# Expert gate and up matrices loaded in two parts by contraction rows, each part with its own signal

## The chip, the cores and the metric

The kernel runs on one core of a Trainium2 chip. The metric is the device time of one execution in microseconds (us). The core has five engines that run their own instruction streams and meet at semaphores: TensorE (PE in the rows), VectorE (DVE), ScalarE (ACT), GpSimd (POOL) and SyncE (SP). Transfers are issued by an engine's queue and carried by 16 DMA engines.

## The reference, cut to what matters

A layer of three token mixers runs first, then a mixture of experts over 576 tokens. Only the experts matter here. There are 32 of them, each token goes to two, and each has three float32 matrices:

```python
D_MODEL = 1024
D_EXPERT = D_MODEL // 2
N_EXPERTS = N_EXPERT_GROUPS * EXPERTS_PER_GROUP   # 4 * 8
...
    def run_block(args):
        xb, e = args
        return (jax.nn.silu(xb @ w_eg[e]) * (xb @ w_eu[e])) @ w_ed[e]
```

Gate (`w_eg`) and up (`w_eu`) are 1024 x 512, down (`w_ed`) is 512 x 1024, so each matrix has 2 MB. The sum over a row of `xb @ w_eg[e]` runs over the 1024 contraction rows.

## The kernel before, in words

The experts are worked in 16 pairs (expert i and expert i + 16, 64 token slots each), all of them, whatever the routing. For pair i TensorE runs this order (`expert_pair`, from line 1048): transposes of the gathered tokens (L1058), six pieces of the previous pair's scatter (L1026, L1027), the gate products and then the up products (both L1073), two scatter pieces, transposes of the hidden values (L1080), two scatter pieces, and the down products (L1093) in two halves. Gate and up are 32 records each in the trace: 8 contraction tiles k by 2 experts j, two records to a matmul. VectorE adds the scatter pieces into `h` (L2005), ScalarE and VectorE make the hidden values.

The weights come through SyncE's queue alone. `load` (L632) waits until the buffer is free and issues two transfers, one per expert of the pair, each 128 partitions by 16 KB: contraction rows 8p to 8p+7 of a matrix lie in partition p, so a partition's 16 KB are one contiguous piece of memory, and tile k of the products is the k-th of those eight rows. Gate has two buffers (`w_g[turn]`), up and down have one each. The loop on SyncE (L664) issues in this order for each i:

```python
load("gate", i + 2, i + 2, i + 2 + EPAIRS, turn)    # waits for gate_done of pair i
load("up", i + 1, i + 1, i + 1 + EPAIRS)            # waits for up_done of pair i
load("down", i + 1, i + 1, i + 1 + EPAIRS)          # waits for down_b of pair i
```

`gate_done`, `up_done` and `down_b` are raised by TensorE after the last product that reads the buffer. TensorE in turn waits for `wg_in`, `wu_in` or `wd_in` to count both transfers of the pair before its first product. GpSimd gathers the next pair's tokens (128 rows of 4 KB) through a queue of its own. After the last pair come the last scatter, a final norm and the output.

Pairs are numbered 0 to 15 in the text; up(i) is the up matrix load of pair i.

Of the kernel before, what the change touches and what calls it, by code (L numbers as in the profile page):

```python
# [34 lines left out]
KD = D // P  # L35
# [225 lines left out]
def trunk_and_experts(nc, a, o):  # L261

    ctx = ExitStack()
    with ctx:
# [6 lines left out]
        def sem(name):  # L271
            return ctx.enter_context(nc.semaphore(name))
# [6 lines left out]
        def take(n):  # L279
            cut[0] += n  # L280
            assert cut[0] <= ARENA, cut[0]
            return cut[0] - n

        def at(off, *dims):
            n = 1
            for d in dims:
                n *= d
            v = arena[:, off:off + n]
            if len(dims) == 2:
                v = v.rearrange("p (a b) -> p a b", a=dims[0])  # L290
            if len(dims) == 3:
                v = v.rearrange("p (a b c) -> p a b c", a=dims[0], b=dims[1])
            return v
# [127 lines left out]
        w_u = at(wexp_off + 8192, 2 * KD, DE)  # L421
        w_d = at(wexp_off + 16384, 2 * (DE // P), D)
# [32 lines left out]
        rank, first, expert, blk_no, place, col, side, is_over, div = (at(take(2 * NT), 2, NT) for _ in range(9))  # L455
# [12 lines left out]
        w_g = [at(wexp_off, 2 * KD, DE), at(take(2 * KD * DE), 2 * KD, DE)]  # L468
# [82 lines left out]
        S = {n: sem(n) for n in names}  # L551
        x_in = [sem(f"x_in{t}") for t in range(NT)]
        wg_in = [sem(f"wg_in{s}") for s in range(2)]
        ko_out = [sem(f"ko_out{s}") for s in range(2)]
        u2_out = [sem(f"u2_out{s}") for s in range(2)]
        unit_in = [sem(f"unit_in{s}") for s in range(NSLOT)]

        unit_in += [sem("out_in")] * NSLOT

        def drained(n):  # L560
# [32 lines left out]
        def _(sp):  # L593
# [8 lines left out]
            for u, unit in enumerate(UNITS):  # L602
# [19 lines left out]
                if unit[0] == "branch":  # L622
                    src = a["w_branch_out"][0, unit[1] * W:(unit[1] + 1) * W, 256 * unit[2]:256 * unit[2] + 256]
                    dst = (raw4 if unit[1] else ring4)[SLOT[u]]
                else:
                    w = a[{"in": "w_in", "gate": "w_gate", "out": "w_out"}[unit[0]]]
                    src = w[0, :, unit[1]:unit[1] + P]
                    dst = raw[SLOT[u]]
# [3 lines left out]
            def load(kind, i, first, second, turn=0):  # L632

                name, dst, used, before, arrived = {
                    "gate": ("w_expert_gate", w_g[turn], "gate_done", 2, wg_in[turn]),
                    "up": ("w_expert_up", w_u, "up_done", 1, S["wu_in"]),
                    "down": ("w_expert_down", w_d, "down_b", 1, S["wd_in"])}[kind]
                if i is not None:
                    sp.wait_ge(S[used], i - before + 1)
                k = (DE if kind == "down" else D) // P  # L640
                for j, w in enumerate((first, second)):
                    half = dst[:, k * j:k * (j + 1), :].rearrange("p k f -> p (k f)").unsqueeze(1)
                    sp.dma_start(half, expert_w(name, w)).then_inc(arrived, 16)

            def expert_w(name, e):

                return a[name][0].rearrange("e (p k) f -> p e (k f)", p=P)[:, bass.ds(e, 1), :]
# [3 lines left out]
            sp.wait_ge(S["so_out"], 32)  # L651
            sp.wait_ge(S["tl_out"], 16 * 6)
            load("gate", None, 0, EPAIRS)

            sp.wait_ge(S["pj_full"], NITEM)

            for s in range(2):
                sp.wait_ge(u2_out[s], 16 * ((NT + 1 - s) // 2))
            load("up", None, 0, EPAIRS)
            load("down", None, 0, EPAIRS)  # L660

            sp.wait_ge(S["xg_in"], 16)
            load("gate", None, 1, 1 + EPAIRS, 1)
            with sp.Fori(0, EPAIRS // 2 - 1) as ii:  # L664
                for turn in range(2):
                    i = 2 * ii + turn
# [16 lines left out]
            for t, (o0, n) in enumerate(TT):  # L683
                sp.wait_ge(S["fin_r"], t + 1)
                dst = o["y_p"][0, o0:o0 + n, :] if t < NT - 1 else o["y_s"][0]
# [9 lines left out]
        def _(pe):  # L695
# [314 lines left out]
            def scatter(i, parts, behind=True):  # L1010

                for k in parts:
                    q, t = divmod(k, NT)
                    o0, n = TT[t]
                    if k == 0:
                        pe.wait_ge(S["hot_r"], i + 1)
                        if behind:
                            pe.wait_ge(S["sc_r"], 2 * NT * i)
                    if k == 3:
                        pe.wait_ge(S["yl_r"], 2 * i + 2)  # L1020
                    pe.wait_ge(S["yl_r"], 2 * i + q + 1)
                    if k >= NBANK:
                        pe.wait_ge(S["sc_r"], 2 * NT * i + k - NBANK + 1)
                    bank = add_bank(k)
                    half = slice(q * 512, (q + 1) * 512)
                    pe.matmul(bank[0:n, :], slot_hot[:, o0:o0 + n], y_high[:, half], start=True, stop=False)  # L1026
                    pe.matmul(bank[0:n, :], slot_hot[:, o0:o0 + n], y_rest[:, half], start=False, stop=True  # L1027
                              ).then_inc(S["sc_ps"], 1)
# [19 lines left out]
            def expert_pair(i, turn, before=True, over=None, first=False):  # L1048
                mix = before and over is None
                pe.wait_ge(S["xg_in"], (i + 1) * 16)  # L1050
                if before:

                    pe.wait_ge(S["hidt_r"], i)
                else:
                    pe.wait_ge(S["routed"], 3)
                for k in range(KD):
                    z = oa if k < KD // 2 else ms
                    m = pe.transpose(z[:, (k % 4) * P:(k % 4 + 1) * P],  # L1058
                                     xg.rearrange("s (p k) -> s k p", k=KD)[:, k, :], ident)
                m.then_inc(S["xt2_ps"], 1)  # L1060
                if mix:
                    scatter(i - 1, range(6), not first)
                pe.wait_ge(S["xt2_a"], i + 1)
                pe.wait_ge(S["xt2_d"], i + 1)
                par, n_turn = turn
                for b, (w, done) in enumerate(((w_g[par], "gate_done"), (w_u, "up_done"))):
                    if b == 0:
                        pe.wait_ge(wg_in[par], (n_turn + 1) * 32)
                    else:
                        pe.wait_ge(S["wu_in"], (i + 1) * 32)  # L1070
                    for k in range(KD):
                        for j in range(2):
                            m = pe.matmul(za[j * BLK:(j + 1) * BLK, b, :], xT[:, k, j * BLK:(j + 1) * BLK],  # L1073
                                          w[:, j * KD + k, :], start=k == 0, stop=k == KD - 1)
                    m.then_inc(S[done], 1)
                if mix:
                    scatter(i - 1, (6, 7))
                pe.wait_ge(S["hid_r"], i + 1)
                for k in range(DE // P):
                    m = pe.transpose(oa[:, k * P:(k + 1) * P],  # L1080
                                     hid.rearrange("s (p k) -> s k p", k=DE // P)[:, k, :], ident)
                m.then_inc(S["hidt_ps"], 1)
                if mix:
                    scatter(i - 1, (8, 9))
                    pe.wait_ge(S["sc_r"], 2 * NT * (i - 1) + 8)
                pe.wait_ge(S["hidt_r"], i + 1)
                pe.wait_ge(S["wd_in"], (i + 1) * 32)
                for q, done in enumerate(("down_a", "down_b")):
                    if before:
                        pe.wait_ge(S["yl_r"], 2 * i + q - 1)  # L1090
                    for k in range(DE // P):
                        for j in range(2):
                            m = pe.matmul(zb[j * BLK:(j + 1) * BLK, q, :], hidT[:, k, j * BLK:(j + 1) * BLK],  # L1093
                                          w_d[:, j * (DE // P) + k, q * 512:(q + 1) * 512],
                                          start=k == 0, stop=k == DE // P - 1)
                    m.then_inc(S[done], 1)
# [35 lines left out]
            ranks()  # L1132
            table()
            expert_pair(0, (0, 0), before=False)
            expert_pair(1, (1, 0), first=True)
            with pe.Fori(1, EPAIRS // 2) as ii:
                expert_pair(2 * ii, (0, ii))
                expert_pair(2 * ii + 1, (1, ii))
# [1220 lines left out]
```

## Time and profile before

| what | value |
|---|---|
| time, median of 3 runs (lowest to highest) | 1258.92 us (1253.73 to 1258.99) |
| time of the profiled execution | 1258.18 us |
| its span, first to last instruction | 1256.1 us |
| mean granted TensorE clock, share of full | 0.961 |
| PE busy | 1140.6 us, 91% of the span |
| expert stage, first gate product to last down product | 759.5 to 1236.3 us |

The profiled execution is 2.1 us longer than its span, and 0.7 us below the median. "Busy" of TensorE in the expert stage and of the DMA engines in the same stage are both near the top of their scales, so the share alone doesn't tell which of them sets the pace.

### The profile page before, as it was taken

To read this page: it belongs to the slowest core of one execution; us is meant where nothing else is said; L and a number is where in the kernel's file an instruction comes from. 1 tells how busy PE (TensorE), PEld (TensorE's weight loads), DVE (VectorE), ACT (ScalarE), POOL (GpSimd) and SP (SyncE) were. 2 spreads that over 40 slices of the span, in tenths; PEclk is the share of its full clock that TensorE was granted. 3 is DMA by queue.
4 is the path that set the end of the run, shared out by engine and by line. 5 is a ranking of instruction groups with operands and counts; after the bars stand their busy time and mean duration, and the time that the engine had idled before them with its cause. 6 is when DMAs were issued, how large, how long until landed. Compare 5 with 4: busy or idle time off the path is not lost.

```text
span 1256.1 us, 16972 instructions
## 1 busy us (share of the span) xinstructions
PE 1140.6 (91%) x6759; PEld 807.6 (64%) x6759; DVE 521.8 (42%) x923; ACT 388.6 (31%) x610; POOL 184.6 (15%) x197
## 2 busy tenths in 40 slices
PE   4899799999999999999999839999999999899995
PEld 3898677877898899999989834433333333333332
DVE  6121466773236565543432351433333333333335
ACT  5312566666556444433421101111111110111113
POOL 7000011101123346542300010000000000000000
PEclk9999899999999999999998958999999999999998
DMA  8264433243221212135271078999999999999982
GB/s 182 56 107 81 88 47 55 43 47 46 50 69 51 84 53 68 60 88 140 85 261 50 34 308 361 426 427 425 427 429 426 430 424 429 428 429 427 426 351 77
DMA packets 96391, 266.77 MB, mean 212 GB/s; under 512 B 4156, under 2 KB 77080, under 8 KB 84040
## 3 DMA queue, kind: packets, MB, share of 16 engines
q1 hardware_dynamic: 89744, 250.36, 56.4%
q0 software_dynamic: 3456, 10.25, 2.2%
q10 hardware_dynamic: 3128, 5.29, 1.2%
q8 instruction: 44, 0.72, 0.2%
q14 instruction: 19, 0.16, 0.0%
HBM read 258.24 MB, written 7.64 MB: 212 GB/s over the span
## 4 chain that ended last, share of the span: by engine, by line
PE 57%; DMA 26%; DVE 8%; ACT 5%; issue 3%; SPq 0%; POOL 0%; DVEq 0%; POOLq 0%
DMA arena<-in_w_expert_up 23%; PE za L1073 12%; PE pj L723 10%; PE pj L725 10%; PE pj L724 10%; DMA ring<-in_w_in 3%; PE pj L750 2%; PE zb L1093 2%; DVE arena L1669 1%; DVE arena L1668 1%; PE zb L848 1%; PE ms L1006 1%; ACT arena L1284 1%; PE zb L846 1%; ACT arena L1286 1%
## 5 line engine op out<-in xcount | busy, mean ns | idle before, releaser
L1073 PE MATMUL za<-arena 128*64 128x512 f32 x1024 | 237.7, 620 | 22.7 <-DMA arena<-in_w_expert_up 21.8
L723 PE MATMUL pj<-u_high_r,ring_r 128*128 128x288 f32 x768 | 237.1, 309 | 9.7 <-DVE ring_r L1552 4.8
L724 PE MATMUL pj<-u_rest_r,ring_r 128*128 128x288 f32 x768 | 227.8, 297 | 0.0
L725 PE MATMUL pj<-u_high_r,ring_r 128*128 128x288 f32 x768 | 227.7, 297 | 0.0
L1073 PEld LDWEIGHTS za<-arena 128*64 128x64 f32 x1024 | 74.1, 142 | 178.0 <-issue 143.6
L723 PEld LDWEIGHTS pj<-u_high_r,ring_r 128*128 128x128 f32 x768 | 145.9, 190 | 17.7 <-issue 10.9
L724 PEld LDWEIGHTS pj<-u_rest_r,ring_r 128*128 128x128 f32 x768 | 146.0, 190 | 2.2 <-issue 1.0
L725 PEld LDWEIGHTS pj<-u_high_r,ring_r 128*128 128x128 f32 x768 | 145.7, 190 | 0.0
L1552 DVE TENSOR_TENSOR ring_r<-ring,ring_r 128x1024 fp32r<-128x1024 f32 x68 | 85.7, 1267 | 124.0 <-ACT ring_r L1172 123.9
L1093 PE MATMUL zb<-arena 128*64 128x512 f32 x512 | 113.4, 595 | 4.3 <-DVE arena L2005 3.0
L1093 PEld LDWEIGHTS zb<-arena 128*64 128x64 f32 x512 | 35.9, 137 | 74.7 <-issue 73.4
L1172 ACT ACTIVATE ring_r<-ring 128x1024 fp32r<-128x1024 f32 x68 | 70.7, 1051 | 41.2 <-DMA ring<-in_w_in 35.4
L2315 POOL COPY arena<-arena 128x1 int32 (+1 forms) x16 | 3.5, 217 | 422.8 <-PE ms L1058 402.9
L2043 DVE SCALAR_TENSOR_TENSOR y_rest<-zb,arena,y_high 128x512 fp32r<-128x512 f32 x32 | 24.0, 751 | 96.4 <-ACT y_high L1445 96.4
L2033 DVE SCALAR_TENSOR_TENSOR arena<-arena,za 128x512 f32<-128x512 f32 x16 | 11.0, 688 | 124.8 <-PE za L1073 124.8
L2005 DVE TENSOR_TENSOR arena<-arena,pj 128x512 f32<-128x512 f32 (+1 forms) x96 | 61.3, 678 | 2.9 <-PE zb L1027 1.0
L1435 ACT ACTIVATE arena<-oa 128x512 f32<-128x512 f32 x16 | 9.6, 598 | 160.9 <-PE oa L1080 160.9
L1252 ACT ACTIVATE arena<-pj,arena 128x288 f32<-128x288 f32 x48 | 23.9, 499 | 107.1 <-PE pj L725 106.9
L1445 ACT ACTIVATE y_high<-zb,arena 128x512 fp32r<-128x512 f32 x32 | 22.0, 687 | 110.6 <-PE zb L1093 110.6
L1433 ACT ACTIVATE arena<-za 128x512 f32<-128x512 f32 x16 | 9.6, 597 | 150.3 <-PE za L1073 150.3
L2029 DVE SCALAR_TENSOR_TENSOR arena<-arena,za 128x512 f32<-128x512 f32 x16 | 11.0, 689 | 100.8 <-ACT arena L1433 100.8
L723 PE MATMUL pj<-ring_r,u_high_r 128*128 128x256 f32 (+1 forms) x160 | 47.5, 297 | 2.8 <-ACT arena L1218 2.8
(424 smaller groups left out, 2034.9 us busy)
## 6 DMA issues: line engine op xcount, KB each, us to landing
arena<-in_w_expert_gate SPq DMA_DIRECT2D x32, 2048.0 KB, 17.0
arena<-in_w_expert_up SPq DMA_DIRECT2D x32, 2048.0 KB, 17.5
arena<-in_w_expert_down SPq DMA_DIRECT2D x32, 2048.0 KB, 18.4
ring<-in_w_in SPq DMA_DIRECT2D x32, 512.0 KB, 8.6
ring<-in_w_gate SPq DMA_DIRECT2D x24, 512.0 KB, 4.2
arena<-in_x_prompt SPq DMA_DIRECT2D x8, 512.0 KB, 6.5
ring<-in_w_branch_out SPq DMA_DIRECT2D x8, 512.0 KB, 3.4
arena<-in_w_branch_out SPq DMA_DIRECT2D x4, 512.0 KB, 3.4
```

The costliest lines, as they stand in the source:

```text
L723: pe.matmul(out, left[0], right[0], start=k == 0, stop=False)
L724: pe.matmul(out, left[0], right[1], start=False, stop=False)
L725: return pe.matmul(out, left[1], right[0], start=False, stop=k == last - 1)
L750: m = pe.matmul(bank[:, 0:HALF], ring4[s][:, k, m_cols], oAT[:, k, cols], start=k == 0, stop=k == WT - 1)
L1073: m = pe.matmul(za[j * BLK:(j + 1) * BLK, b, :], xT[:, k, j * BLK:(j + 1) * BLK], w[:, j * KD + k, :], start=k == 0, stop=k == KD - 1)
L1093: m = pe.matmul(zb[j * BLK:(j + 1) * BLK, q, :], hidT[:, k, j * BLK:(j + 1) * BLK], w_d[:, j * (DE // P) + k, q * 512:(q + 1) * 512], star ...
L1172: act.activation(high_r[s], raw[s], ACT.Copy).then_inc(S["high_r"], 1)
L1252: m = act.activation(gsb[k % 2], bank[:, 0:HALF], ACT.Tanh, scale=0.5, bias=cpar[:, j:j + 1])
L1445: act.activation(y_high[:, half], zb[:, q, :], ACT.Copy, scale=weight_now).then_inc(S["yh_r"], 1)
L1552: dve.tensor_tensor(rest_r[s], raw[s], high_r[s], ALU.subtract).then_inc(S["rest_r"], 1)
L2005: dve.tensor_tensor(v, v, add_bank(k)[0:n, :], ALU.add).then_inc(S["sc_r"], 1)
L2043: dve.scalar_tensor_tensor(out=y_rest[:, half], in0=zb[:, q, :], scalar=weight_now, in1=y_high[:, half], op0=ALU.mult, op1=ALU.subtract).t ...
```

## The change

Each gate and up matrix is loaded in two parts: contraction tiles 0 to 3 of both experts, then tiles 4 to 7 of both experts. Each part is a transfer of 128 partitions by 8 KB, and the two parts raise different semaphores. TensorE waits for the first part before tile 0 and for the second before tile 4. The semaphores of the second parts are ones that were used once earlier in the kernel (and stand at 16, hence `MORE`). Down stays as it was. The buffers and the points at which they are freed are as before.

```diff
+        wg_more, wu_more = (S["kp_in"], S["vp_in"]), S["gmix_in"]
+        MORE = 16
...
-                    "gate": ("w_expert_gate", w_g[turn], "gate_done", 2, wg_in[turn]),
-                    "up": ("w_expert_up", w_u, "up_done", 1, S["wu_in"]),
-                    "down": ("w_expert_down", w_d, "down_b", 1, S["wd_in"])}[kind]
+                    "gate": ("w_expert_gate", w_g[turn], "gate_done", 2, (wg_in[turn], wg_more[turn])),
+                    "up": ("w_expert_up", w_u, "up_done", 1, (S["wu_in"], wu_more)),
+                    "down": ("w_expert_down", w_d, "down_b", 1, (S["wd_in"],))}[kind]
...
-                for j, w in enumerate((first, second)):
-                    half = dst[:, k * j:k * (j + 1), :].rearrange("p k f -> p (k f)").unsqueeze(1)
-                    sp.dma_start(half, expert_w(name, w)).then_inc(arrived, 16)
+                kp = k // len(arrived)
+                for part, landed in enumerate(arrived):
+                    for j, w in enumerate((first, second)):
+                        lo = k * j + kp * part
+                        piece = dst[:, lo:lo + kp, :]
+                        n = piece.shape[1] * piece.shape[2]
+                        sp.dma_start(piece.rearrange("p k f -> p (k f)").unsqueeze(1),
+                                     expert_w(name, w)[:, :, n * part:n * (part + 1)]).then_inc(landed, 16)
...
                     for k in range(KD):
+                        if k == KD // 2:
+                            if b == 0:
+                                pe.wait_ge(wg_more[par], (n_turn + 1) * 32 + MORE)
+                            else:
+                                pe.wait_ge(wu_more, (i + 1) * 32 + MORE)
```

On SyncE, the second turn of the loop body, before the change (one row per transfer; waits are semaphore names):

```order
L643 ISA [waits gate_done]
L643 DMA arena<-in_w_expert_gate 128x4096
L643 ISA
L643 DMA arena<-in_w_expert_gate 128x4096
L643 DMA arena<-in_w_expert_up 128x4096 [waits up_done]
L643 DMA arena<-in_w_expert_up 128x4096
L643 DMA arena<-in_w_expert_down 128x4096 [waits down_b]
L643 DMA arena<-in_w_expert_down 128x4096
```

The same place on SyncE after the change:

```order
L650 ISA [waits gate_done]
L650 DMA arena<-in_w_expert_gate 128x2048
L650 ISA
L650 DMA arena<-in_w_expert_gate 128x2048
L650 ISA
L650 DMA arena<-in_w_expert_gate 128x2048
L650 ISA
L650 DMA arena<-in_w_expert_gate 128x2048
L650 DMA arena<-in_w_expert_up 128x2048 [waits up_done]
L650 DMA arena<-in_w_expert_up 128x2048 x3
L650 DMA arena<-in_w_expert_down 128x4096 [waits down_b]
L650 DMA arena<-in_w_expert_down 128x4096
```

Gate and up are four transfers of half the width in place of two; the order of the three matrices and what each waits for did not move.

On TensorE, the gate and up products of one pair before the change (za is the PSUM tile of both products):

```order
L1073 MATMUL za<-arena 64x512 [waits wg_in1,xt2_d,xt2_a]
L1073 MATMUL za<-arena 64x512 x15
L1070 REGISTER_ALU
L1073 MATMUL za<-arena 64x512 [waits wu_in]
L1073 MATMUL za<-arena 64x512 x15
```

And after it:

```order
L1086 MATMUL za<-arena 64x512 [waits wg_in1,xt2_d,xt2_a]
L1086 MATMUL za<-arena 64x512 x7
L1086 MATMUL za<-arena 64x512 [waits vp_in]
L1086 MATMUL za<-arena 64x512 x7
L1078 REGISTER_ALU
L1086 MATMUL za<-arena 64x512 [waits wu_in]
L1086 MATMUL za<-arena 64x512 x7
L1084 REGISTER_ALU
L1086 MATMUL za<-arena 64x512 [waits gmix_in]
L1086 MATMUL za<-arena 64x512 x7
```

No product moved; a second wait (`vp_in` here for gate, `gmix_in` for up) stands in the middle of each run of 16. The next wait of TensorE on a load, that of the down products on `wd_in`, stands where it stood.

## Rows read from the trace of the kernel before

**Rows 1.** The page, part 2: 40 equal slices of the span.

```profile
DMA  8264433243221212135271078999999999999982
GB/s 182 56 107 81 88 47 55 43 47 46 50 69 51 84 53 68 60 88 140 85 261 50 34 308 361 426 427 425 427 429 426 430 424 429 428 429 427 426 351 77
```

**Rows 2.** Stretches: length; busy of PE, PEld, DVE, ACT, POOL; PEclk, DMA share, GB/s.

```profile
760.00:770.00 10.00, 10.00 (x44) 3.49 (x42) 0.69 (x1) 0.60 (x1) 0.68 (x1) 0.89 0.88 339
...
823.42:1191.54 368.12, 343.75 (x1537) 136.79 (x1537) 121.35 (x205) 38.15 (x61) 13.80 (x24) 0.97 1.01 427
900.00:910.00 10.00, 10.00 (x48) 4.60 (x46) 5.21 (x9) 1.28 (x2) 1.16 (x2) 1.00 0.99 423
910.00:920.00 10.00, 7.51 (x28) 2.18 (x26) 0.69 (x1) 0.60 (x1) 0.00 (x0) 0.83 1.01 428
...
1220.00:1230.00 10.00, 10.00 (x48) 4.08 (x46) 3.73 (x6) 1.09 (x2) 0.00 (x0) 1.00 0.17 72
```

**Rows 3.** Waits of TensorE from 780 to 1240 us: total, times, longest.

```profile
PE za L1073 <- DMA arena<-in_w_expert_up: 21.8, 13, 2.5
...
PE zb L1093 <- DMA arena<-in_w_expert_down: 0.6, 1, 0.6
```

**Rows 4.** The chain that ended last, two turns of its repeating part.

```profile
892.71 22.97 DMA arena<-in_w_expert_up
...
915.72 8.81 PE za L1073 x32
...
924.97 21.23 DMA arena<-in_w_expert_up
...
946.24 7.11 PE za L1073 x32
```

**Rows 5.** Timeline of TensorE: up products (L1073) and down products (L1093).

```profile
823.42 7.09 PE L1073 MATMUL za<-arena 128*64 128x512 f32 x32 [0.52 <-DMA arena<-in_w_expert_up]
833.70 7.09 PE L1093 MATMUL zb<-arena 128*64 128x512 f32 x32 [0.64 <-DMA arena<-in_w_expert_down]
...
915.72 8.78 PE L1073 MATMUL za<-arena 128*64 128x512 f32 x32 [2.49 <-DMA arena<-in_w_expert_up]
...
946.24 7.09 PE L1073 MATMUL za<-arena 128*64 128x512 f32 x32 [1.06 <-DMA arena<-in_w_expert_up]
...
1191.54 7.09 PE L1073 MATMUL za<-arena 128*64 128x512 f32 x32 [1.03 <-DMA arena<-in_w_expert_up]
1201.65 7.09 PE L1093 MATMUL zb<-arena 128*64 128x512 f32 x32 [0.48 <-DVE arena L2005]
```

**Rows 6.** Timeline of SyncE's queue: issue start and length of both transfers.

```profile
902.16 0.81 SPq L643 DMA_DIRECT2D arena<-in_w_expert_down  x2
913.41 0.86 SPq L643 DMA_DIRECT2D arena<-in_w_expert_gate  x2
924.55 0.81 SPq L643 DMA_DIRECT2D arena<-in_w_expert_up  x2
```

**Rows 7.** DMA view, 850 to 1150 us: a load's size, and the gather.

```profile
arena<-in_w_expert_gate SPq DMA_DIRECT2D x20, 2048.0 KB, 18.5
...
arena<-u2d,arena POOLq DMA_INDIRECT x10, 10.9
```

**Rows 8.** The chain's last part: pair 15, from its transposes to its down products.

```profile
1208.74 0.64 PE oa L1058 x4
...
1212.84 13.88 PE za L1073 x64
...
1229.27 7.04 PE zb L1093 x32
```

**Rows 9.** Stretches with 4 KB, 512 B and 16 KB rows; columns as in rows 2.

```profile
3.00:7.00 4.00, 0.00 (x0) 0.00 (x0) 0.15 (x1) 2.50 (x4) 4.00 (x3) 1.00 1.01 390
564.00:569.00 5.00, 5.00 (x40) 5.00 (x39) 1.59 (x2) 1.45 (x2) 0.80 (x1) 1.00 1.11 289
740.00:747.00 7.00, 3.72 (x18) 3.72 (x18) 3.02 (x9) 0.00 (x0) 0.00 (x0) 0.50 1.02 435
```

## The prediction, made before the changed kernel was run

> **What bounds the kernel now.** I read the page's slices first. From slice 25 to slice 37 the DMA engines stand at 9 tenths or more and move 424 to 430 GB/s in every slice [rows 1]; nothing before comes near that for long. So the expert stage is where transfers could be the limit, and the change touches nothing else. The question is whether TensorE or the transfers set its pace, since both are nearly full.
>
> The stretch from the first to the last up product that waited on its load settles it. It runs from 823.42 to 1191.54 us, 12 pairs [rows 5], so a pair takes 368.12 / 12 = 30.68 us. In that time the DMA share is 1.01 and the rate 427 GB/s [rows 2]. A pair needs six loads of 2048 KB plus a gather of 128 rows of 4 KB [rows 7]: 6 x 2.097 + 0.524 = 13.107 MB, and 13.107 MB / 427 GB/s = 30.70 us. The pair's time is its bytes over the rate, with nothing left over.
>
> TensorE needs less. Pair 15 finds all its data in place and runs without waiting for a load: from the end of the down products of pair 14 (1208.74) to the end of its own (1229.27 + 7.04 = 1236.31) it takes 27.57 us [rows 8]. The difference, 3.1 us per pair, is waiting and what follows from it. The waits of TensorE put it on one place, the up load: 21.8 us in 13 waits, against 0.6 us once for the down load [rows 3]. The timeline shows them alternate: 2.49 us, then 1.06 us [rows 5]. After a 2.49 us wait the same 32 records take 8.78 us instead of 7.09 [rows 5], with a granted clock of 0.83 over that stretch against 1.00 in the one before it [rows 2], that is, part of it at the lower of TensorE's two levels, 1.2 instead of 2.4 GHz. So the up load costs TensorE (2.49 + 1.69 + 1.06) / 2 = 2.6 us per pair. It is this that the change addresses.
>
> The chain that ended last repeats two steps: 21 to 23 us of an up load, then 7 to 9 us of up products that free the buffer for the next [rows 4]. It looks as if ending the products sooner would shorten the loop. The issues show why not: when up is issued at 924.55, the gate of 913.41 and the end of the down of 902.16 are still queued [rows 6]. The load itself is 4.19 MB, 9.8 us at 427 GB/s; the other 11 to 13 us of its 21 to 23 are the queue ahead of it. An earlier issue waits longer in that queue and lands at the same time.
>
> **The change, part by part.**
>
> *Earlier start of up.* The first part of up lands 4.9 us before the whole (half of 9.8). TensorE reaches up when gate ends, 2.49 us before 915.72 in one pair and 1.06 us before 946.24 in the next [rows 5]. Both are later than the first part's landing, so up starts there without a wait; four tiles take 3.5 us, and the second part is in by then (2.49 < 3.5). The wait of 21.8 us goes, and so does the 1.69 us of slow products: up ends 1.06 to 4.2 us earlier.
>
> *What is late next.* Behind up stand 2.7 us of scatter and transposes, then the down products, which wait for the down load. That load follows up in the queue: 9.64 us behind it at 435 GB/s [rows 9], and at most 10.28 us, which is where TensorE waited for it once (823.42 to 833.70) [rows 5]. At present the down products start 10.1 us after up's (1191.54 to 1201.65) [rows 5], so the slack is under half a microsecond. What up gains, the down wait takes: about 3.1 us per pair, less where the clock falls after it. Two turns hold 6.2 us, 1.7 of them in slow products, so the waits are some 4.5 us per two pairs and 27 us over 12. Gate waits for nothing now (no row of [rows 3] names it), so its two parts give nothing.
>
> *Throughput.* The bytes are the same and the queue is never empty, so the loop keeps its 30.7 us. The reading that ends it is the landing of down(14), at or before 1201.65; everything after it is TensorE and the vector engines, as before, because pair 15 waits for no load: even the last one, down(15), is in by 1222 or so (the share falls to 0.17 from 1220 on [rows 2]) and is wanted at 1229.27 [rows 8]. At this end the gain is 10.11 - 9.64 = 0.47 us at most; if the wait before down(14) is of the long kind its products are slower by 1.7 us. I take an even chance: -0.25 + 0.85 = **+0.6 us**.
>
> *Smaller rows, more loads.* Each gate or up load becomes two, with rows of 8 KB. From 765 us, where the DMA engines fill (a share of 0.88 from 760 to 770 [rows 2]), to 1201 us are 436 / 30.68 = 14.2 turns, so 57 more loads, each with 8 more rows per DMA engine than there were (128 / 16). No row shows 8 KB rows; the nearest bound the price:
> - Rows of 16 KB alone, without a gather, ran at 435 GB/s [rows 9], where a turn would take 30.13 us. The loop's loss against that is 0.55 us per turn, over 56 rows per engine and turn (6 x 8 and 8 of the gather): 9.8 ns per row at most. 57 x 8 x 9.8 ns = 4.5 us.
> - Rows of 512 B (128 columns of a trunk weight) ran at 289 GB/s [rows 9]: 28.3 ns per row, of which 18.8 ns are its bytes at 435 GB/s. The rest, 9.5 ns, gives 4.3 us.
> - Rows of 4 KB in loads of 512 KB (the input tokens) ran at 390 GB/s [rows 9], 17.4 ns per row over the bytes: 7.9 us. That stretch is the start of the kernel, with small transfers of parameters beside it, so it is the upper end.
> - Below: the cost of a row may lie under the bytes of the next one, then it is 0. A gain isn't excluded by any row either: if deeper queueing brought the loop to 435 GB/s, it is -0.55 x 14.2 = -7.8 us.
> I take half of what the nearest row allows, **+2.2 us**, between nothing and 4.5.
>
> In the Trainium skill, DMA: Bandwidth & Descriptors, section Bandwidth, a rule speaks against the change: loads should have at least 1 MiB, and its table gives 341 GB/s for one load of 1 MB against 425 for 16 MB. The new loads have exactly 1 MiB; by that table, as an estimate, gate and up would move at 341 GB/s and the stage would be some 70 us longer. The trace here doesn't bear that out: with loads queued behind each other, pieces of 512 KB still ran at 390 GB/s [rows 9].
>
> *Issue and waits.* SyncE issues four transfers in place of two: 1.7 us instead of 0.86 [rows 6], while 10 us or more stand in the queue; without that cover it would be 0.86 us per matrix. Behind its issue of gate stands only up, which waits for TensorE anyway. TensorE's two more waits stand inside a run of products; where the data is there, such a wait shows no gap: gate and up of pair 15 run 64 records in 13.88 us, 217 ns each, across one [rows 8]. Cost 0.
>
> **Sum.** 1258.18 (profiled time) + 0.6 + 2.2 = 1261.0 us. The median of the runs shown is 0.7 us above the profiled time, well inside the scatter, so I leave it at 1261.
>
> **The rivals.**
> - *Rows and loads cost what the 4 KB rows paid* (slower): 7.9 us from the same 57 loads, 1258.2 + 0.6 + 7.9 = 1266.7 us. For it: the queue has no spare time, so any cost per row or load shows in full. Against: the 16 KB and 512 B rows agree on about half of it. It decides (over 0.5%, above 1265.2 us) from 14 ns per row. Chance 0.15.
> - *The up chain is the limit after all* (faster): the loop holds some starvation, and up freed 1 to 4 us earlier fills it, up to 435 GB/s: 1258.2 + 0.6 - 7.8 = 1251.0 us. For it: the chain of waits runs through up in every pair [rows 4]. Against: a DMA share of 1.01 over 368 us, and over 11 us queued at each up issue. Chance 0.08.
> - *TensorE becomes the limit*: the wait before down lowers the clock for longer than the one before up does. Its work of 27.57 us plus one slow run of 1.7 us is 29.3 us; it needs another 1.4 us per pair to pass 30.68. All the down products at the lower level cost 7.1 us more, 34.7 us per pair, 1258 + 14 x 4 = 1314 us. Against: after waits as long as these only 1.69 us were lost. Chance 0.02.
> - *The parts land together*, engines drifting so far apart that the first signal comes with the second: then the up wait stays, and so does the time, 1258 to 1262 us. It counts with the forecast.
>
> **How the numbers follow.** The forecast has the remaining 0.75: 1261 us, its own range 1257 to 1264 (prices 0 to 4.5 us, ends -0.5 to +1.7). To leave out no more than 2 in 10 the range reaches to the slower rival and half way to the faster one: 1254 to 1267 us. A measurement of this kernel can tell about 0.5%, 6.3 us, from no change. Faster than 1252.6 us: 0.08. Slower than 1265.2 us: the first and third rival, 0.17. Between: 0.75.
>
> **What would show it.** In the profile after, TensorE's waits on the up load should fall from 21.8 us to under 5, and waits of the down products on the down load rise from 0.6 to 20 to 30 us in a dozen waits. The 8.78 us runs should move from up to down. Twelve pairs should again take 368 to 372 us at a DMA share of 1.0 and 422 to 427 GB/s, with more and smaller packets. If that stretch takes 375 us or more, the price per row was too small; if it takes under 363, the queue was starved before and I misread the share. I am wrong as well if the down products don't wait: then the down load isn't what comes late next.

## The result, and the profile after

The changed kernel takes 1262.1 us in the median of 17 runs (1259.13 to 1265.51), the kernel before 1257.86 us beside it (17 runs). The ratio is 1.0036, 95% interval 1.0024 to 1.0047: 3 to 6 us slower, less than the 0.5% that the prediction called a change. The prediction said 1261 us.

The slices of the page show the expert stage at the same share as in [rows 1] and at a slightly lower rate:

```profile
DMA  8364533243221212135271089999999999999982
GB/s 175 62 107 81 88 46 56 43 47 47 50 69 51 84 52 68 60 88 140 85 266 62 26 315 390 423 423 422 424 425 424 422 424 424 424 424 422 423 351 77
```

Thirteen slices at 424 to 430 have become thirteen at 422 to 425. The stretch view, with columns as in [rows 2], gives the same over the pairs that wait, and one stretch with a low clock:

```profile
830.85:1202.46 371.61, 342.11 (x1536) 138.35 (x1537) 121.08 (x204) 38.04 (x60) 13.84 (x24) 0.97 1.01 423
...
920.00:930.00 10.00, 6.67 (x19) 1.91 (x19) 1.80 (x4) 0.20 (x1) 0.00 (x0) 0.66 1.00 416
```

The waits of TensorE from 780 to 1240 us, which answer to [rows 3]:

```profile
PE zb L1106 <- DMA arena<-in_w_expert_down: 30.7, 12, 3.4
PE zb L1106 <- DVE arena L2018: 0.3, 1, 0.3
PE pj L1034 <- issue: 0.3, 1, 0.3
```

The up load is gone from the list, and the down load has its place. TensorE's timeline shows the down products that answer to [rows 5], the first and the last that waited among them:

```profile
830.85 7.09 PE L1106 MATMUL zb<-arena 128*64 128x512 f32 x32 [1.57 <-DMA arena<-in_w_expert_down]
...
923.83 10.08 PE L1106 MATMUL zb<-arena 128*64 128x512 f32 x32 [3.33 <-DMA arena<-in_w_expert_down]
...
1047.66 7.09 PE L1106 MATMUL zb<-arena 128*64 128x512 f32 x32 [3.35 <-DMA arena<-in_w_expert_down]
...
1202.46 7.09 PE L1106 MATMUL zb<-arena 128*64 128x512 f32 x32 [1.65 <-DMA arena<-in_w_expert_down]
```

From the first to the last of these lie 12 pairs: (1202.46 - 830.85) / 12 = 30.97 us per pair, where it was 30.68. That is 0.29 us in each of 14.2 turns, 4.1 us. The tail adds next to nothing: from the start of pair 14's down products (1202.46) to the end of the span (1257.1) are 54.6 us, against 54.5 from 1201.65 to 1256.1 before. The profiled execution reached its experts 3.0 us earlier than that of before (756.47 against 759.49), in a part that the change doesn't touch, so its own time of 1259.17 us shows only 1 us of the 4. Counted from the first gate product to the end of the span, it is the 4: 500.6 us against 496.6.

SyncE's issues answer to [rows 6]:

```profile
900.00 0.81 SPq L650 DMA_DIRECT2D arena<-in_w_expert_down  x2
911.26 1.91 SPq L650 DMA_DIRECT2D arena<-in_w_expert_gate  x4
917.98 1.77 SPq L650 DMA_DIRECT2D arena<-in_w_expert_up  x4
```

Up is issued 6.7 us after gate, where 11.1 us lay between them in that pair of [rows 6] and 8.1 us in the next: up's products now follow gate's without a wait, so up's buffer is freed sooner after gate's. The change does what it says.

### The profile page after: what moved, and what is told of

The parts are those of the page before. It is cut to its first block, busy times and chain, and to the rows that moved or that the text cites. A ratio compares the mean times of both kernels' runs of the same rounds, so it can differ in the third digit from the quotient of the medians.

```text
span 1257.1 us, 17155 instructions
## 1 busy us (share of the span) xinstructions
PE 1134.2 (90%) x6759; PEld 805.2 (64%) x6759; DVE 521.8 (42%) x923; ACT 388.8 (31%) x610; POOL 184.9 (15%) x197
## 4 chain that ended last, share of the span: by engine, by line
PE 58%; DMA 25%; DVE 8%; ACT 5%; issue 3%; SPq 0%; POOL 0%; DVEq 0%; POOLq 0%
DMA arena<-in_w_expert_down 21%; PE pj L731 10%; PE zb L1106 10%; PE pj L732 10%; PE pj L733 10%; PE za L1086 5%; DMA ring<-in_w_in 3%; PE pj L758 2%; DVE arena L1682 1%; DVE arena L1681 1%; PE zb L856 1%; PE ms L1014 1%; ACT arena L1297 1%; PE zb L854 1%; ACT arena L1299 1%
## 5 line engine op out<-in xcount | busy, mean ns | idle before, releaser
L1086 PE MATMUL za<-arena 128*64 128x512 f32 x1024 | 224.6, 597 | 0.9 <-ACT arena L1443 0.9
L1106 PE MATMUL zb<-arena 128*64 128x512 f32 x512 | 124.1, 641 | 31.8 <-DMA arena<-in_w_expert_down 30.7
L1106 PEld LDWEIGHTS zb<-arena 128*64 128x64 f32 x512 | 38.7, 147 | 110.5 <-issue 109.2
```

## The experiments

Two questions were put to the chip. Is the early start worth nothing because bytes set the pace (theory), or did it give something that the smaller rows hid? And is the loss of 0.29 us per turn paid per row, per load, or for reading the source in steps? Against the kernel before, a turn of the changed kernel has 4 more loads and 32 more rows per DMA engine.

**One load for both experts, rows of 8 KB.** The changed kernel, with one transfer per part:

```diff
+                    if len(arrived) == 2 and not over:
+                        n = kp * dst.shape[2]
+                        both = a[name][0].rearrange("(s e) (p k) f -> p s e (k f)", s=2, p=P)
+                        sp.dma_start(dst.rearrange("p (s k) f -> p s (k f)", s=2)[:, :, n * part:n * (part + 1)].unsqueeze(2),
+                                     both[:, :, bass.ds(first, 1), n * part:n * (part + 1)]).then_inc(landed, 16)
+                        continue
```

> Rows of 8 KB in two parts with two signals, as in the change, but one load carries a part for both experts, so gate and up take two loads each, as many as before the change, instead of four. A turn of the expert loop took 30.68 us before and 30.97 us after the change. If the loss is paid per row (theory), a turn stays at 30.97 us and the time within 1 us of the changed kernel, about 4 us above the kernel before. If it is paid per load (rival), a turn falls back to 30.68 us and the time to that of the kernel before.

Measured: 1263.55 us, ratio to before 1.0051 (1.0034 to 1.0069). The timeline's first and last waiting down products:

```profile
832.00 7.09 PE L1116 MATMUL zb<-arena 128*64 128x512 f32 x32 [1.68 <-DMA arena<-in_w_expert_down]
...
1203.29 9.94 PE L1116 MATMUL zb<-arena 128*64 128x512 f32 x32 [3.33 <-DMA arena<-in_w_expert_down]
```

371.29 / 12 = 30.94 us per turn, with as many loads as before the change. The loss stays, within the 0.03 us between the two traces, so it is not paid per load.

**One load for both experts, rows of 16 KB.** The kernel before, with three loads per pair instead of six:

```diff
+                if not over:
+                    both = a[name][0].rearrange("(s e) (p k) f -> p s e (k f)", s=2, p=P)
+                    sp.dma_start(dst.rearrange("p (s k) f -> p s (k f)", s=2).unsqueeze(2),
+                                 both[:, :, bass.ds(first, 1), :]).then_inc(arrived, 16)
+                    return
```

> The kernel before the change, with one load for both experts of a matrix pair: rows of 16 KB, three loads per pair instead of six, one signal per matrix. If loads cost nothing by themselves (theory: rows do), the time is that of the kernel before, within 1.5 us. If each load costs the 73 ns that the changed kernel's turn gives when it is put down to loads (0.29 us over four more), a turn falls by 0.22 us and the time by 3 us.

Measured: 1258.85 us, ratio 1.0002 (0.9987 to 1.0017). A gain of 3 us would be 0.9976, outside the interval. The up products that waited, the first and the last:

```profile
854.52 8.78 PE L1082 MATMUL za<-arena 128*64 128x512 f32 x32 [2.65 <-DMA arena<-in_w_expert_up]
...
1191.30 7.09 PE L1082 MATMUL za<-arena 128*64 128x512 f32 x32 [0.85 <-DMA arena<-in_w_expert_up]
```

336.78 us for 11 turns, 30.62 each. Half the loads moved the turn by 0.06 us. Even if all of that were put down to loads, it would be 0.02 us each, and the four more loads of the changed kernel would explain 0.08 of its 0.29 us.

**Rows of 4 KB.** The changed kernel with each part in two loads:

```diff
-                for part, landed in enumerate(arrived):
+                per = 2 if len(arrived) == 2 else 1
+                kp //= per
+                for part in range(per * len(arrived)):
+                    landed = arrived[part // per]
```

> The changed kernel with each part cut once more: rows of 4 KB, eight loads per matrix pair of gate or up, two signals as in the change. Against the kernel before, a turn has 96 more rows per DMA engine (4 matrices x 3 x 8) and 12 more loads; the change had 32 and 4, and lost 0.29 us. If the loss grows with either, a turn takes 30.68 + 0.87 = 31.55 us, and the time is 12 us above the kernel before. If rows of 4 KB pay what they paid at the start of the kernel (17.4 ns each over their bytes, 128 per engine and turn), a turn takes 2 us more and the time is 25 to 30 us above it.

Measured: 1272.05 us, ratio 1.0109 (1.0091 to 1.0128), 13 us above before. Its first and last waiting down products:

```profile
835.13 7.09 PE L1109 MATMUL zb<-arena 128*64 128x512 f32 x32 [2.75 <-DMA arena<-in_w_expert_down]
...
1213.63 7.09 PE L1109 MATMUL zb<-arena 128*64 128x512 f32 x32 [2.22 <-DMA arena<-in_w_expert_down]
```

378.50 / 12 = 31.54 us, as expected for a loss that grows with the rows: 0.86 us for 96 rows, 9.0 ns per row, against 0.29 us for 32, 9.1 ns. The price of 17.4 ns that [rows 9] allowed for 4 KB rows does not hold in a full queue.

**Rows of 8 KB from a source read in one stretch.** The kernel before, with one signal and its loads as they were; only the destination of each partition's 16 KB is in two pieces:

```diff
+                    if kind != "down":
+                        two = dst.rearrange("p (a s k) f -> p a s (k f)", a=2, s=2)[:, :, j, :].unsqueeze(1)
+                        rows2 = a[name][0].rearrange("e (p a k) f -> p e a (k f)", p=P, a=2)
+                        sp.dma_start(two, rows2[:, bass.ds(w, 1), :, :]).then_inc(arrived, 16)
+                        continue
...
-                                          w[:, j * KD + k, :], start=k == 0, stop=k == KD - 1)
+                                          w[:, (k // 4) * KD + j * 4 + k % 4, :], start=k == 0, stop=k == KD - 1)
```

> The kernel before the change with its loads, order and single signal, but the gate and up buffers are laid out so that each partition's 16 KB of source land in two separate pieces of 8 KB; the source is read in one contiguous stretch per partition. If the loss belongs to pieces of 8 KB (theory), a turn takes 30.97 us and the time is 4 us above the kernel before, although nothing else of the change is there. If it comes from reading the source in 8 KB steps at a distance of 16 KB (rival), or from the second signal, the time is that of the kernel before.

Measured: 1263.71 us, ratio 1.0042 (1.0026 to 1.0057). The up products that waited, the first and the last:

```profile
822.59 7.09 PE L1078 MATMUL za<-arena 128*64 128x512 f32 x32 [1.54 <-DMA arena<-in_w_expert_up]
...
1193.93 7.09 PE L1078 MATMUL za<-arena 128*64 128x512 f32 x32 [2.75 <-DMA arena<-in_w_expert_up]
```

371.34 / 12 = 30.95 us. The DMA view from 850 to 1150 us shows that the rows were really cut, with packets, MB and share of time of SyncE's queue here and in the kernel before:

```profile
q1 hardware_dynamic: 13303, 122.30, 97.2%
...
q1 hardware_dynamic: 8466, 123.24, 96.6%
```

The whole loss is there without a second signal, more loads or a source in steps. It belongs to the pieces of 8 KB in which a row is moved, and it is enough that the destination breaks the row. Why a piece costs what it does is not shown.

**Both parts waited for at once, beside the changed kernel.** The changed kernel without its early start:

```diff
-                        if k == KD // 2:
+                        if k == 0:
```

> The changed kernel, with TensorE waiting for both parts before tile 0 of gate and of up: rows, loads and signals as changed, but no early start. If the early start is worth nothing (theory), the wait of TensorE goes back from the down load to the up load and the time stays within 1.5 us of the changed kernel, run beside it. If it gave something back that the smaller rows hid (rival), the time rises above it by what it gave, 2 us or more.

> The changed kernel as it is, on the same chip as the run before it, for the difference between the two: 1262 us, 4 us above the kernel before.

Measured: 1263.17 us without the early start, 1263.39 us with it, 1258.02 us for the kernel before on the same chip (ratios 1.0050, 1.0034 to 1.0066, and 1.0043, 1.0026 to 1.0061). The waits of TensorE without it, from 780 to 1240 us:

```profile
PE za L1086 <- DMA arena<-in_w_expert_up: 30.8, 13, 2.8
PE zb L1106 <- DVE arena L2018: 3.1, 9, 0.4
```

30.8 us on the up load against 30.7 on the down load with it: the same waiting at the other place, and the same time within what six runs of each can tell, about 2 us. The early start is worth nothing that shows here. The second trace of the changed kernel also says how well a turn repeats, by its first and last waiting down products:

```profile
834.52 7.09 PE L1106 MATMUL zb<-arena 128*64 128x512 f32 x32 [1.52 <-DMA arena<-in_w_expert_down]
...
1205.91 8.78 PE L1106 MATMUL zb<-arena 128*64 128x512 f32 x32 [3.35 <-DMA arena<-in_w_expert_down]
```

371.39 / 12 = 30.95 us, 0.02 us from the first trace, where the loss is 0.29.

**Up freed early without smaller rows.** The kernel before, with half of the up products left out, so its result is another:

```diff
-                    for k in range(KD):
+                    last_k = KD if b == 0 else KD // 2
+                    for k in range(last_k):
```

> The kernel before the change with its loads and signals, but TensorE leaves out the second half of the up products (contraction tiles 4 to 7 of up, so the result is another). Up is freed 3.5 us earlier in every pair, as the change was to do, and nothing is paid in rows. If the bytes of the loads set the pace (theory), a turn stays at 30.7 us, TensorE waits longer, and only what lies outside the loaded stretch gets shorter: 3.5 us in pair 15 and up to 3 us in the first pairs, 4 to 7 us in all. If the chain from up load to up products sets it (rival), each of 12 turns loses 3.5 us and the time falls by 40 us or more.

Measured: 1256.03 us, ratio 0.9973 (0.9959 to 0.9988), 3 us less and not 4 to 7. The down products that waited, the first and the last:

```profile
802.61 8.78 PE L1094 MATMUL zb<-arena 128*64 128x512 f32 x32 [4.42 <-DMA arena<-in_w_expert_down]
...
1201.21 9.56 PE L1094 MATMUL zb<-arena 128*64 128x512 f32 x32 [4.03 <-DMA arena<-in_w_expert_down]
```

398.60 / 13 = 30.66 us per turn. TensorE has 3.5 us less to do in every pair, and down(14) starts 0.4 us earlier than in [rows 5], in an execution that had reached its experts 0.6 us earlier (758.90): the first pairs gave nothing. Of the 3.5 us saved in pair 15, 2.5 went to the slow products after the last wait (9.56 instead of 7.09). That accounts for the 1.4 us between the two profiled executions; the rest of the 3 us between the medians is not traced. The chain of [rows 4] through the up load is not what sets the pace.

**Fewer bytes where no wait was.** The kernel before, with one down load of two after pair 0 (the second expert's products then use an old matrix, so the result is another):

```diff
+                    if kind == "down" and i is not None and j == 1:
+                        continue
...
-                pe.wait_ge(S["wd_in"], (i + 1) * 32)
+                pe.wait_ge(S["wd_in"], (i + 2) * 16)
```

> The kernel before the change, but after pair 0 only the first expert's down matrix is loaded (the second expert's products use the stale one, so the result is another). No wait of TensorE fell on the down load before, so by the waits it would be worth nothing. If bytes set the pace, a turn needs 13.11 - 2.10 = 11.01 MB, 25.8 us at 427 GB/s, which is less than TensorE's 27.57 us: a turn falls to 27.6 to 28 us, and the time by 12 x 2.9 = 35 us, up to 40 with the last pairs. If only the up load mattered, by the one wait that is seen, the turn stays at 30.7 us.

Measured: 1220.09 us, ratio 0.969 (0.9668 to 0.9712), 39 us less. Its down products come every 27.65 us, with no wait on any load:

```profile
859.75 7.09 PE L1095 MATMUL zb<-arena 128*64 128x512 f32 x32
...
887.39 7.09 PE L1095 MATMUL zb<-arena 128*64 128x512 f32 x32
...
915.05 7.09 PE L1095 MATMUL zb<-arena 128*64 128x512 f32 x32
```

That is close to the 27.57 us read from [rows 8]. TensorE's list had this load once before, with 0.6 us [rows 3], and yet halving its bytes shortens the turn by 3 us, since the up load stands behind it in the same queue.

**Late gates.** If bytes set the pace, TensorE's spare 3.1 us per pair can only be used where the bytes end. In the kernel before, the last byte lands by about 1222 us, but TensorE then still has part of pair 15 to do, to 1236 us: gate(15) had come ahead of up(14) and down(14), which TensorE needed first. The last four turns were written out in another order:

```diff
-            with sp.Fori(0, EPAIRS // 2 - 1) as ii:
+            with sp.Fori(0, EPAIRS // 2 - 3) as ii:
...
+            for i in range(EPAIRS - 6, EPAIRS - 2):
+                load("up", i + 1, i + 1, i + 1 + EPAIRS)
+                load("down", i + 1, i + 1, i + 1 + EPAIRS)
+                load("gate", i + 2, i + 2, i + 2 + EPAIRS, i % 2)
```

> The kernel before the change with another order of issue in the last four turns: up and down of the next pair go ahead of the gate of the pair after it (in the queue of loads gate stands one pair ahead instead of two). Rows, loads and bytes are the same. If bytes set the pace, the last byte still lands at about 1221 us, but TensorE, which has 3.1 us to spare per pair, is no longer a pair behind it: the last down products start when their load is in, at 1222 us instead of 1229, and the time falls by 5 to 7 us, to 1252 us. If TensorE's own work bounds the last pairs, as the chain of before says from 1201 us on, it falls by 1.5 us or less.

Measured: 1253.86 us, ratio 0.9957 (0.9942 to 0.9973), 5 us less than before. The last two up products and the last down products:

```profile
1185.95 7.09 PE L1077 MATMUL za<-arena 128*64 128x512 f32 x32 [2.49 <-DMA arena<-in_w_expert_up]
...
1215.32 7.09 PE L1077 MATMUL za<-arena 128*64 128x512 f32 x32 [1.21 <-DMA arena<-in_w_expert_up]
...
1225.25 7.09 PE L1097 MATMUL zb<-arena 128*64 128x512 f32 x32 [0.29 <-DVE arena L2009]
```

TensorE waits for up(15) itself, and its last down products start at 1225.25 instead of the 1229.20 of the kernel before, although this execution reached its experts 1.3 us later (760.83):

```profile
1229.20 7.09 PE L1093 MATMUL zb<-arena 128*64 128x512 f32 x32
```

The stretches show what is left, a dip where the order changes:

```profile
1060.00:1070.00 10.00, 9.22 (x41) 3.23 (x39) 3.90 (x8) 0.60 (x1) 0.97 (x1) 1.00 1.00 424
1070.00:1080.00 10.00, 9.63 (x44) 3.94 (x44) 3.00 (x5) 0.60 (x1) 0.00 (x0) 1.00 0.99 397
1080.00:1090.00 10.00, 9.65 (x48) 4.60 (x48) 3.89 (x8) 1.97 (x3) 0.45 (x2) 1.00 0.97 397
1090.00:1100.00 10.00, 10.00 (x46) 3.42 (x46) 3.81 (x7) 0.60 (x1) 0.70 (x1) 1.00 0.97 382
```

**Late gates, in a step.** To close the dip, the first of the four turns issues gate between up and down:

```diff
+                if i == EPAIRS - 6:
+                    load("gate", i + 2, i + 2, i + 2 + EPAIRS, i % 2)
                 load("down", i + 1, i + 1, i + 1 + EPAIRS)
-                load("gate", i + 2, i + 2, i + 2 + EPAIRS, i % 2)
+                if i > EPAIRS - 6:
+                    load("gate", i + 2, i + 2, i + 2 + EPAIRS, i % 2)
```

> The run with late gates moved 3 MB too little between 1070 and 1100 us, where its order changes: 397, 397 and 382 GB/s instead of 427, or 2.5 us of transfers, because up and down of pair 11 were issued one behind the other with no gate between them. Here the first of the four turns issues up, gate, down and the other three up, down, gate. If that dip is what is left (theory), the time falls by another 2 us, to about 1251.5 us; if the late down of pair 11 holds TensorE up instead (rival), it stays at 1254 us or rises.

Measured: 1255.59 us, ratio 0.9975 (0.9964 to 0.9987): the 2 us more that were expected did not come. The timeline, the stretches and SyncE's queue say where they went, in an execution that took 2.7 us longer than the median of its kernel:

```profile
1113.22 9.94 PE L1100 MATMUL zb<-arena 128*64 128x512 f32 x32 [5.40 <-DMA arena<-in_w_expert_down]
```

```profile
1080.00:1090.00 10.00, 9.79 (x48) 4.60 (x48) 3.87 (x9) 1.97 (x3) 0.59 (x2) 1.00 1.00 418
...
1120.00:1130.00 10.00, 10.00 (x50) 4.72 (x48) 5.67 (x9) 1.83 (x3) 1.15 (x2) 1.00 0.61 220
```

```profile
1105.31 0.81 SPq L643 DMA_DIRECT2D arena<-in_w_expert_up  x2
1123.20 0.80 SPq L643 DMA_DIRECT2D arena<-in_w_expert_down  x2
```

The dip before 1100 us became smaller, but down(11) landed late, its products ended late, and they hold the next down (issued at 1123.20) and, behind it in SyncE's order, the next gate. The queue ran dry at 1120 us, for about 5 us (an estimate from 220 GB/s instead of 427 over 10 us). The version of four even turns has the lowest time of the kernels that do the whole work; the two were not run beside each other, and their intervals overlap.

## Why the prediction was right, point by point

*What bounds the kernel* was right. The turn stayed at its bytes over the rate: 13.107 MB in 30.97 us are 423 GB/s, as the stretch row says. Halving a load for which TensorE had waited 0.6 us in all took 39 us; ending the up products 3.5 us earlier took nothing from the turn.

*Earlier start of up, and what is late next* were right. The up wait of 21.8 us is gone, and 30.7 us in 12 waits stand on down, where 27 us in a dozen waits were worked out; 12 turns that are each 0.29 us longer make up for the difference. That the early start came out as worth nothing is borne out by the pair of runs with and without it, 0.2 us apart, to about 2 us. The slow products moved too, but not as told: the prediction tied them to the length of the wait, and five of the 12 waited runs after the change were slow, while two of the seven that followed waits of 3.3 us and more were not. Where they were slow they lost up to 3.0 us (10.08 against 7.09), not the 1.69 us of the prediction. No wait stands before the second part of gate or up, as was said.

*Throughput and the tail* were right in kind. The tail was put at +0.6 us: -0.25 for an earlier landing of down(14) and +0.85 for slow products behind it. From the first gate product to down(14) lie 446.0 us, against 442.2 before, 0.3 less than the 4.1 us that the turns lost; behind it stands +0.2, since the products of down(14) ran at full pace after their wait. So the tail was about -0.1 us.

*Smaller rows, more loads* had the right mechanism and half its size. The prediction allowed at most 9.8 ns per row, 4.5 us, from the nearest row, and took half, 2.2. It was 9.1 ns, and 57 x 8 x 9.1 ns = 4.1 us. But that 9.8 came so near is luck. It set the loop against a stretch of 16 KB rows alone, and both carry the same 48 rows of 16 KB per turn, so the difference between them is no price of those rows. Its 435 GB/s were also read over 7 us only; the same length a microsecond earlier or later reads 428:

```profile
739.00:746.00 7.00, 2.72 (x13) 2.72 (x13) 3.85 (x14) 0.00 (x0) 0.00 (x0) 0.50 1.01 428
740.00:747.00 7.00, 3.72 (x18) 3.72 (x18) 3.02 (x9) 0.00 (x0) 0.00 (x0) 0.50 1.02 435
741.00:748.00 7.00, 4.46 (x20) 4.34 (x20) 2.41 (x7) 0.00 (x0) 0.00 (x0) 0.50 1.00 428
```

With 428 the same sum gives about 1 ns. The 512 B rows (9.5 ns) were the sounder guide, since there the rows differ; with their price the sum would have been 1263. What the loop loses against 16 KB rows alone, if anything, stays open. The experiments also settle what the prediction left together: it is paid per piece (30.94, 30.95 and 30.97 us in three kernels that share only the 8 KB pieces) and not per load (30.62 us with half the loads).

*The sum* came nearer than its terms. A rise of 2.8 us was forecast and 4.2 measured, median against median: the row term was 1.9 us too small, the tail some 0.7 us too large, and the kernel before ran 0.3 us below the base of the sum.

The Trainium skill, DMA: Bandwidth & Descriptors, section Bandwidth, names a fixed overhead of about 3 cycles per packet on a bus inside the DMA engine; if that bus runs at the 850 MHz that the section gives for the fabric, that is an estimate of 3.5 ns. The runs show a fixed cost per piece as well, but 9 ns; whether it is the same one, no run shows. The rule of at least 1 MiB per load, in the Trainium skill, DMA: Bandwidth & Descriptors, section Rules for kernel authors, is not borne out where loads queue behind each other: with loads of 512 KB the turn of 31.54 us is explained by its rows alone, and joining loads to 4 MB gained nothing clear of noise.

*The rivals.* The faster one (a starved queue) is refuted by the kernel with half the up products, whose turn was 30.66 us although up was issued early. The slower one had the right sign; its price, 17.4 ns per row, was nearly twice the measured one. TensorE did not become the limit: the turn stayed at 30.97 us although some products were slower than that rival had reckoned. And the parts did not land together, since no wait on up is left.

## What to carry to other kernels

When a stage's time is its bytes over the rate that the DMA engines reach, an earlier signal only moves the wait to the next load, and a finer split adds its price per piece: here 9 ns per piece and DMA engine, at 8 KB and at 4 KB, whatever the number of loads. Before splitting, divide the bytes of a turn by the rate; if the quotient is the turn, look at the order of the last loads instead, where TensorE's slack can still be spent.

## What was not expected of the hardware

The DMA share doesn't show the price of small pieces: it reads 1.0 at 427, 423 and 416 GB/s alike (pieces of 16, 8 and 4 KB), so only the rate tells. And the fall of TensorE's clock did not follow from the wait before it alone: after waits of 3.3 us the same 32 records took 7.09, 8.78 or 10.08 us, with a granted clock of 1.00 in some stretches and 0.66 in that of 920 to 930 us. A wait of 2.49 us, too, was followed by 8.78 us in the kernel before [rows 5] and by 7.09 us with late gates (the line at 1185.95). What decides between them is left open.
